# Two transformer blocks on one core: SBUF buffers moved by 64 to 448 bytes

## What was changed

The helper that places buffers adds 64 bytes for every edge at or below the buffer's place in kilobytes. `raw` (0 KB) and `w_hi` (24 KB) stay. `w_lo` (56 KB) moves by 64 bytes, what lies from 88 KB by 128, `ht_hi` (96) by 192, `ht_lo` (104) by 256, `gt_hi` and what shares its place (112) by 320, `gt_lo` (134) by 384, and all from 156 KB up by 448. Sizes, instructions, waits and their order are the same.

```diff
         def sb(name, kb, shape, dt=F32):
 
-            return nc.alloc_sbuf_tensor_at(name, shape, dt, offset=int(base + kb * 1024))
+            off = 64 * sum(kb >= edge for edge in (56, 88, 96, 104, 112, 134, 156))
+            return nc.alloc_sbuf_tensor_at(name, shape, dt, offset=int(base + kb * 1024) + off)
```

## What the kernel has to compute

```python
for l in range(DEPTH):                      # first block
    h = rms_norm(x, norm_mix_pre[l])
    z = jnp.einsum('bsd,dn->bsn', h, w_in[l])
    ...
    a_out = hgrn2_mixer(zq, zf_f, zf_b, zi, zg, lb_fwd_all[l], lb_bwd_all[l], hg_norm[l])
    b_out = spatial_gating(zu, zv, sg_w[l], sg_b[l], sg_ln_g[l], sg_ln_b[l])
    merged = (jax.nn.sigmoid(ga) * jnp.einsum('bsv,vd->bsd', a_out, w_a[l])
              + jax.nn.sigmoid(gb) * jnp.einsum('bsw,wd->bsd', b_out, w_b[l]))
    x = x + rms_norm(jnp.einsum('bsd,de->bse', merged, w_out[l]), norm_mix_post[l])
    ...                                     # SwiGLU 1024 -> 2816 -> 1024, and a gated embedding
for i in range(DEPTH_2):                    # second block, two layers
    mod = c_act @ w_ada[i] + b_ada[i]
    sh1, sc1, g1, sh2, sc2, g2 = jnp.split(mod, 6, axis=-1)
    h = modulate(rmsnorm(x, norm_mix_g[i]), sh1, sc1)
    m = fourier_mixer(h, ...) if i % 2 == 0 else retention_mixer(h, ...)
    x = x + g1[:, None, :] * m
    h = modulate(rmsnorm(x, norm_ffn_g[i]), sh2, sc2)
    x = x + g2[:, None, :] * swiglu(h, w_ffn_in[i], w_ffn_out[i])
return modulate(rmsnorm(x, final_norm_g), shf, scf)
```

## Baseline

| | |
|---|---|
| time, median of 3 runs | 1133.09 us (1132.83 to 1134.09) |
| span of the profiled execution | 1130.7 us |
| TensorE (PE) matmuls busy | 1121.9 us, 99% |
| TensorE weight loads (PEld) busy | 958.3 us, 85% |
| VectorE (DVE) busy | 848.1 us, 75% |
| ScalarE (ACT) busy | 544.5 us, 48% |
| GpSimd (POOL) busy | 31.3 us, 3% |
| granted TensorE clock, mean | 0.999 of full speed |
| DMA | 259.82 MB, mean 230 GB/s |

### Profiler output for the unedited kernel

The page is one execution under the profiler, slowest core; times in us unless marked ns, Lnnn a source line. Parts: engine busy times, 40 slices in busy tenths (PEclk is TensorE's granted clock), DMA queues, the critical chain, the costliest instruction groups (busy, mean ns, idle before and its releaser), DMA issues.

```text
span 1130.7 us, 14049 instructions
## 1 busy us (share of the span) xinstructions
PE 1121.9 (99%) x5824; PEld 958.3 (85%) x5824; DVE 848.1 (75%) x971; ACT 544.5 (48%) x552; POOL 31.3 (3%) x51
## 2 busy tenths in 40 slices
PE   9999999999999999999999999999999999999997
PEld 7998998888888888888888888889988888888886
DVE  7899879977676767566677677479977866767675
ACT  6756456624644344355645353453433435434432
POOL 1000000000100000000000000000001000000000
PEclk9999999999999999999999999999999999999999
DMA  8864553457566778544477768557763664877760
GB/s 292 307 244 149 200 184 138 153 190 299 186 250 272 283 275 307 206 147 149 149 254 269 300 259 325 194 210 289 294 221 112 242 242 162 306 291 262 308 234 38
DMA packets 37967, 259.82 MB, mean 230 GB/s; under 512 B 4240, under 2 KB 4752, under 8 KB 7440
## 3 DMA queue, kind: packets, MB, share of 16 engines
q1 hardware_dynamic: 36000, 251.67, 60.3%
q0 software_dynamic: 1616, 7.08, 1.7%
q10 hardware_dynamic: 288, 0.17, 0.1%
HBM read 257.86 MB, written 1.05 MB: 229 GB/s over the span
## 4 chain that ended last, share of the span: by engine, by line
PE 97%; DVE 1%; issue 1%; DMA 1%; ACT 0%; SPq 0%; POOLq 0%; POOL 0%; DVEq 0%
PE pair L488 28%; PE pair L481 20%; PE pair L571 12%; PE pair L553 12%; PE pair L518 5%; PE pair L514 5%; PE pair L591 4%; PE tp L639 3%; PE tp L727 3%; PE tp L1010 1%; PE tp L754 1%; PE tp L986 1%; DMA raw<-stream 1%; PE pair L854 1%; PE pair L948 1%
## 5 line engine op out<-in xcount | busy, mean ns | idle before, releaser
L1470 DVE TENSOR_TENSOR w_lo<-raw,w_hi 128x2048 fp32r<-128x2048 f32 x180 | 409.4, 2288 | 79.3 <-ACT w_hi L1038 78.9
L1038 ACT ACTIVATE w_hi<-raw 128x2048 fp32r<-128x2048 f32 x180 | 344.5, 1917 | 229.1 <-DMA raw<-stream 133.2
L488 PE MATMUL pair<-w_hi,ht_lo 128*128 128x512 f32 x456 | 177.9, 390 | 0.0
L488 PE MATMUL pair<-w_lo,ht_hi 128*128 128x512 f32 x456 | 177.6, 389 | 0.0
L488 PE MATMUL pair<-w_hi,ht_hi 128*128 128x512 f32 x456 | 177.4, 389 | 0.0
L1479 DVE SCALAR_TENSOR_TENSOR raw<-raw,crow 128x1024 f32<-128x1024 f32 x112 | 132.3, 1219 | 0.3 <-DMA raw<-stream 0.3
L488 PEld LDWEIGHTS pair<-w_hi,ht_lo 128*128 128x128 f32 x456 | 85.6, 188 | 18.0 <-DVE ht_lo L1530 0.5
L488 PEld LDWEIGHTS pair<-w_lo,ht_hi 128*128 128x128 f32 x456 | 85.6, 188 | 17.9
L488 PEld LDWEIGHTS pair<-w_hi,ht_hi 128*128 128x128 f32 x456 | 85.6, 188 | 17.5
L481 PE MATMUL pair<-w_hi,ht_lo 128*128 128x512 f32 x328 | 92.6, 404 | 0.0
L1156 ACT ACTIVATE prod<-pair 128x512 f32<-128x512 f32 x33 | 19.7, 598 | 149.6 <-PE pair L488 149.6
(11 more groups left out here) (318 smaller groups left out, 1807.0 us busy)
## 6 DMA issues: line engine op xcount, KB each, us to landing
raw<-stream SPq DMA_DIRECT2D x236, 1024.0 KB, 4.9
raw<-stream SPq DMA_DIRECT2D x8, 256.0 KB, 6.3
xres<-x SPq DMA_DIRECT2D x2, 512.0 KB, 5.0
prow<-rows POOLq DMA_DIRECT2D x1, 1024.0 KB, 9.2
xres<-x POOLq DMA_DIRECT2D x2, 512.0 KB, 5.1
dt<-decay POOLq DMA_DIRECT2D x1, 1024.0 KB, 9.1
csr<-dft POOLq DMA_DIRECT2D x1, 768.0 KB, 6.0
sgw<-sg_wT POOLq DMA_DIRECT2D x1, 512.0 KB, 5.6
```

What stands on the lines that cost most here:

```text
L488: mm = pe.matmul(pair[use % 2][:, t, :], a[:, 4 * c + k, t * P:(t + 1) * P], b[:, w % WS, k * 512:(k + 1) * 512], start=(c == 0 and k == 0 ...
L1038: sc.activation(w_hi[:, w % WS, :], raw[:, n % RAW, :], ACT.Copy).then_inc(hi_done, 1)
L1470: v.tensor_tensor(w_lo[:, w % WS, :], raw[:, n % RAW, :], whi32[:, w % WS, :], ALU.subtract).then_inc(raw_done, 1)
```

## A guess before measuring

The prediction took TensorE to bound the kernel, with 97% of the chain; an unchanged matmul pace and a few tenths at either edge summed to 0.0 us, giving 1133.2 us, range 1130.8 to 1136.5 us.

## Measured

The edit cost 1.3% of the run time.

The kernel became slower: 1148.12 us median of 4 runs (1146.43 to 1148.18) against 1133.09 us. The ratio is 1.0127, with a 95% interval of 1.0113 to 1.0142. That is 15.0 us, and far outside the range that was predicted. In the changed kernel every line of the source has a number one higher, so L488 of before is L489 here.

What follows compares the result with a forecast made beforehand.

Steps and rivals of the forecast that it cites:

- where the time could be lost: Whole kernel: only the matmul pace, or a few microseconds at the start and end, could move the time.
- The tenths of a microsecond allowed for the first loads: Start: input loads move by 448 bytes; were their 5.0 us a tenth longer, that is 0.5 us.
- the pace read as a constant: TensorE matmuls: one column per cycle plus 13.3 ns per matmul at both sizes, which placement leaves alone.
- the sum of 0.0 us: Whole kernel: no net change expected, with a few tenths of a microsecond at either edge.
- the pace hardly knows which operands are read: TensorE: 36 matmuls with other buffers at the same line take 227.5 ns each, against 226.7 ns.
- a clash of addresses would grow with the columns: TensorE matmuls: 13.3 ns is left over at both 256 and 512 columns, so it was read as no clash.
- The slower rival: Weight loads off a 512-byte line: one more fetch, 3.3 ns on some 4,500 wide matmuls, about 1148 us; slower 0.12.
- The faster rival: TensorE matmuls: the 13.3 ns is a clash between weight and column reads that new places loosen; over 0.2% faster 0.08.

## Review

### Why the prediction was wrong

**What it said, and the main cause.** The prediction was no change, 1133.2 us; the kernel took 1148.12 us. TensorE bounds the kernel, and the main cause of the loss is that its pace depends on where the operands that are loaded and those that stream past them lie relative to each other within 256 bytes. With all buffers moved by the same 64 bytes the kernel took 1133.31 us, and with everything above the weights moved by 256 bytes 1133.13 us, both as before. With everything above the weights moved by 128 bytes it took 1151.51 us, and with the low weights alone displaced by 64 bytes (all above them by 256, which counts as no move) 1148.14 us, the whole loss of the change. In the changed kernel the matmuls of 512 columns, in which `w_hi` or `w_lo` streams past a loaded tile of activations, start every 231.4 ns (with `ht`) and 232.7 ns (with `gt`) instead of 227.4 and 227.3 ns. On 3,696 of them that is 15.4 us; 2.1 us are won back on matmuls of 256 columns, and 2.1 us lost on the rest. Of this last loss, 1.9 us lie in the opening, where the clock rose to full speed at 10.1 instead of 4.5 us; it is not shown that the change did that.

**Right: where the time could be lost.** It held that only the pace of the matmuls, or a few microseconds at the ends, could move the time. The chain is 97% TensorE before and after, the splits on VectorE and ScalarE kept their 2288 and 1917 ns to within 1 ns, the input still lands in 5.0 us, and TensorE's waits add up to 1.6 us after 2.1 us. The tenths of a microsecond allowed for the first loads weren't needed. The opening did become 1.9 us longer in the profiled execution, but by the clock, for which the prediction had no term.

**The step that failed: the pace read as a constant.** The prediction took 226.7 ns for 512 columns and 120.0 ns for 256, found one column per cycle at 2.4 GHz and 13.3 ns left over in both, and read these as "a cost of each instruction, which placement leaves alone". From this came the sum of 0.0 us. The arithmetic was right and the reading wrong. Equal remainders for two sizes only showed that both were measured at the same distance between operands, namely zero. With the activations moved by 192 bytes, 256 columns took 2.72 us for 24, 113.3 ns, so half of the 13.3 ns was no fixed cost at all; 512 columns took 229.2 ns. In the changed kernel the distances within one stretch of equal matmuls go from 225 to 242 ns, in an order that repeats in 26 of 27 such stretches.

**Also failed: "the pace hardly knows which operands are read".** The comparison behind it was with other activation buffers, read by the same line of the source: 36 matmuls at 227.5 ns each. But all the main operands of the kernel before start on the same place modulo 256 bytes (whole or quarter kilobytes from a base that is a multiple of 256), so the comparison held constant just what the change varies. The trace did have a sign: behind each group of four transposes five or nine distances, after a first long one, were uneven, 224 to 236 ns, before they settled at 227 ns. A fixed cost would not need to settle.

**Also failed: "a clash of addresses would grow with the columns".** The loss is 4.0 and 5.4 ns on 512 columns, and on 256 columns, where weights are the loaded tile, there is a gain of 2.2 ns. So the loss does not grow with the columns, and a remainder that is the same for two sizes could not rule placement out.

**The slower rival named the size, for another reason.** It said that weight tiles starting off a 512-byte line might cost one more fetch and lead to about 1148 us, by 3.3 ns on some 4,500 matmuls. The number came out nearly right by luck: the trace has 3,924 matmuls of 512 columns, for which the same 3.3 ns give 13 us and about 1146 us. And starting off such a line costs nothing: all buffers 64 bytes on, or the activations 256 bytes on, left the time at 1133.3 and 1133.1 us. The faster rival, a clash of weight and column reads that new places loosen, is closest to what the 256-column matmuls did, but it was not worth more than 2.1 us here.

**Rivals to the cause.** Contention with the other engines is out: with VectorE and ScalarE both idle the mean distance went from 227.1 to 231.7 ns, with both busy from 227.8 to 231.4 ns. So are the DMAs: with no packet under way it went from 227.0 to 231.9 ns. A cost that hangs on each matmul's own pair of operands is out: with the low weights alone moved it gave 228.0 ns and 1133 to 1134 us, and 231.7 ns and 1148.14 us were measured. In that kernel steps between two matmuls whose operands had not moved against each other went from 227.1 to 232.2 ns, and in each stretch of equal sequence the distances settled at 226 to 227 ns and left them only from the first matmul that read the low weights. So what one matmul does at a displaced place shifts those behind it. Consistently, the single parts don't add up: putting the low weights back in the changed kernel returns 5.6 us (1142.55 us), while moving them alone costs 15.5 us; counted from the first wide matmul to TensorE's last, 4.3 and 13.6 us.

**What stays open.** That the effect is relative, repeats within 256 bytes and carries on to later matmuls is shown. The mechanism is not. One guess, which no run tested, is that the load of a coming weight tile and the stream of the present matmul read the same memory and must be kept out of each other's way, so that starts settle into a rhythm; the profile shows no such thing directly, and each weight load has 188 ns in both traces. Places finer than 64 bytes were not tried, nor 64 bytes between all activations and all weights. Also open is the opening: in the traces before, with all buffers 64 bytes on, with the activations 256 bytes on, and with the low weights put back the clock was up at 3.9 to 5.2 us, in the other four at 9.3 to 10.3 us. All eight run the same matmuls until then, so it may be chance; at most 1.9 of the 15.0 us hang on it, and the fastest run of the changed kernel, 1146.43 us, is still 12.3 us above the slowest of the kernel before. With 192 bytes it matters more: there 1.9 us of the 3.9 us may be of this kind, and the matmul distances of its trace explain only 0.8 us.

The Trainium skill, TensorE: Matmul & The Clock Gate, section Step-by-step: what each phase is for, says that TensorE has two independent read ports and that loading the next tile's weights takes no read bandwidth from the running matmul. No run here shows the ports. But by that rule alone placement would leave the pace as it was, and here it went from 227.4 to 231.4 ns, so it can't be the whole account. The same page, section Wait — 56ns, not 53.3ns?, has 215.7 ns from start to start for 512 columns at full clock; the best settled pace in this kernel was 226.7 ns, with a weight load for each matmul, and the measurement decides.

### What to carry to other kernels

In this kernel, bound by TensorE and with a new weight tile for each matmul, the start addresses of loaded and streamed operands modulo 256 bytes were worth up to 1.7% of the time: of the places tried, the same one for all was best for 512 columns (226.7 ns, up to 232.7 elsewhere), and 192 bytes of distance best for 256 columns with the weights loaded (113.3 instead of 120.0 ns). If a buffer is moved or a small one put in front of others, keep the large operands' places relative to each other, or shift all by the same amount. And a steady remainder in a trace is evidence of a fixed cost only if what the change varies was also varied in the trace.

### What the runs showed of the hardware that was not expected

- A pure shift of SBUF buffers, by 64 to 448 bytes and always by multiples of 64, changed the time by up to 18.8 us of 1133 (128 bytes between weights and activations). The mean granted clock was 0.998 to 0.999 in all of them.
- The start-to-start distance of matmuls settles into a rhythm that depends on the places: constant 227 ns at distance 0, a cycle of three (226, 229, 232 ns) at 192 bytes, of seven (228 to 241 ns) at 128 bytes. With the places of the change it repeats after 24, as the order of the operands does.
- At 192 bytes a 512-column matmul gets slower (229.2 ns) and a 256-column one faster (113.3 ns), so no one distance was best for both kinds in these runs (in the first the activations are loaded, in the second the weights).
- Moving one operand buffer by 64 bytes (15.5 us) cost as much as moving them all to different places (15.0 us).
